# Expert outputs of a mixture-of-experts block: scatter-add into the residual rows in place of a slot array and a combining stage

**Trace summary.** The page is one execution under the profiler, slowest core; times in us unless marked ns, Lnnn a source line. Parts: engine busy times, 40 slices in busy tenths (PEclk is TensorE's granted clock), DMA queues, the critical chain, the costliest instruction groups (busy, mean ns, idle before and its releaser), DMA issues. The chain is left out here.

```text
span 2742.0 us, 33301 instructions
## 1 busy us (share of the span) xinstructions
PE 2425.7 (88%) x11014; PEld 1966.3 (72%) x11015; DVE 1632.9 (60%) x1870; ACT 1193.7 (44%) x1284; POOL 374.4 (14%) x588
## 2 busy tenths in 40 slices
PE   7999999999999789867999993999999899998830
PEld 6788787878788667756888882788887677786630
DVE  5679668676856356546345335554446766557756
ACT  4566565645555322213112212444445656456632
POOL 3043315230500000000000001000000000100024
PEclk8999999999999899988999995999999999999975
DMA  7585666756464889967455425664668977779759
GB/s 130 149 213 161 185 189 199 217 164 177 141 178 139 261 218 274 279 186 225 150 184 185 134 77 192 223 244 154 243 217 318 323 262 263 292 274 327 289 199 365
DMA packets 476276, 589.73 MB, mean 215 GB/s; under 512 B 50832, under 2 KB 314000, under 8 KB 474640
## 3 DMA queue, kind: packets, MB, share of 16 engines
q1 hardware_dynamic: 430208, 425.93, 51.0%
q10 hardware_dynamic: 33712, 119.71, 11.1%
q0 software_dynamic: 12256, 42.80, 4.8%
HBM read 452.96 MB, written 135.41 MB: 215 GB/s over the span
## 5 line engine op out<-in xcount | busy, mean ns | idle before, releaser
L74 PE MATMUL a_ps<-h_hi,ring_hi 128*128 128x512 f32 x1152 | 457.1, 397 | 11.3 <-DVE ring_lo L124 9.1
L76 PE MATMUL a_ps<-h_hi,ring_lo 128*128 128x512 f32 x1152 | 452.0, 392 | 0.0
L75 PE MATMUL a_ps<-h_lo,ring_hi 128*128 128x512 f32 x1152 | 451.3, 392 | 0.0
L124 DVE TENSOR_TENSOR ring_lo<-ring_raw,ring_hi 128x1024 fp32r<-128x1024 f32 x208 | 255.1, 1231 | 226.2 <-ACT ring_hi L117 226.0
L2070 DVE TENSOR_TENSOR w_in_lo<-w_in_raw,w_in_hi 128x2048 fp32r<-128x2048 f32 x128 | 287.6, 2289 | 55.8 <-ACT w_in_hi L2000 55.8
L117 ACT CAST ring_hi<-ring_raw 128x1024 fp32r<-128x1024 f32 x208 | 217.1, 1044 | 218.7 <-PE s_ps_b L76 148.8
L74 PEld LDWEIGHTS a_ps<-h_hi,ring_hi 128*128 128x128 f32 x1152 | 218.1, 189 | 63.1 <-DVE ring_lo L124 11.6
L2000 ACT CAST w_in_hi<-w_in_raw 128x2048 fp32r<-128x2048 f32 x128 | 237.5, 1906 | 44.0 <-PEq L1629 27.4
L76 PEld LDWEIGHTS a_ps<-h_hi,ring_lo 128*128 128x128 f32 x1152 | 217.8, 189 | 47.1
L75 PEld LDWEIGHTS a_ps<-h_lo,ring_hi 128*128 128x128 f32 x1152 | 218.4, 190 | 44.9
L74 PE MATMUL e_ps_g<-w_in_hi,e_xt_hi 128*128 (+1 forms) x376 | 157.8, 420 | 52.1 <-DVE w_in_lo L2070 42.9
(11 more groups left out here) (387 smaller groups left out, 4685.7 us busy)
## 6 DMA issues: line engine op xcount, KB each, us to landing
ring_raw<-in_w_in_dram SPq DMA_DIRECT2D x144, 512.0 KB, 4.6
w_in_raw<-in_expert_w_gate_dram SPq DMA_DIRECT2D x32, 2048.0 KB, 8.4
w_in_raw<-in_expert_w_up_dram SPq DMA_DIRECT2D x32, 2048.0 KB, 13.8
w_down_raw<-in_expert_w_down_dram ACTq DMA_DIRECT2D x31, 2048.0 KB, 13.7
y_slots<-e_y ACTq DMA_DIRECT2D x47, 512.0 KB, 4.9
y_slots<-a_none SPq DMA_DIRECT2D x33, 512.0 KB, 6.1
ring_raw<-in_w_lru_out_dram SPq DMA_DIRECT2D x32, 512.0 KB, 5.9
ring_raw<-in_w_s_out_dram SPq DMA_DIRECT2D x32, 512.0 KB, 4.6
```

What stands on the lines that cost most here:

```text
L74: nc.tensor.matmul(out, l_hi, r_hi, start=start, stop=False)
L75: nc.tensor.matmul(out, l_hi, r_lo, start=False, stop=False)
L76: return nc.tensor.matmul(out, l_lo, r_hi, start=False, stop=stop)
L124: self.nc.vector.tensor_tensor(self.lo[:, slot, :, :], self.raw[:, slot, :, :], self.hi[:, slot, :, :].bitcast(F32), ALU.subtract).then_in ...
```

**Starting point.**

| what | value |
|---|---|
| median of three runs | 2749.65 us (2744.98 to 2753.09) |
| profiled execution, its own time | 2743.75 us |
| its span | 2742.0 us |
| busy: PE, VectorE, ScalarE, GpSimd | 2425.7, 1632.9, 1193.7, 374.4 us |
| moved over DMA | 589.73 MB, mean 215 GB/s |
| zero fills of the slot array (front stage) | 33 of 512 KB |
| stores of y to the slot array | 47 shown, 512 KB, median 4.9 us to landing (2.7 to 9.6) |
| gathers of the expert stage | 48, median 8.3 us to landing |
| a short VectorE step of placement (128 by 64) | 0.2 us |
| square, VectorE pass over a 128 by 1024 tile, last stage | 1.06 us (with its read of the sum 1.2), 1.3 us |

**Task.**

```python
    gate = p_g * (top_p / jnp.sum(top_p, axis=-1, keepdims=True))
    expert_id = g_idx[:, None] * EXPERTS_PER_GROUP + top_i.astype(jnp.int32)
...
    def expert_block(args):
        tok, wt, e = args
        xb = h_pad[tok]
        y = (jax.nn.silu(xb @ w_gate[e]) * (xb @ w_up[e])) @ w_down[e]
        return y * wt[:, None].astype(y.dtype)
...
    out = jnp.zeros((n_tok + 1, d), h.dtype).at[slot_tok].add(y.reshape(-1, d).astype(h.dtype))[:n_tok]
...
        x = x + hierarchical_moe(rms_norm(x, norm_ffn[l]), router_group_w[l], router_group_b[l], ...)
    return rms_norm(x, norm_final)
```

**Change tried.** The slot array, its fills and its stores go. Placement computes for each slot also the row of its gate and the row of x2 that it belongs to (an empty slot gets one of 128 spare rows behind x2), and the gates are stored to memory. In the expert stage GpSimd gathers the 128 gates of a tile beside its rows, ScalarE scales y by them while it copies it out of PSUM, and GpSimd adds the 128 scaled rows to x2 with one indirect transfer that accumulates. It waits for each such transfer before the next one, and ScalarE waits for it before it writes y again. The last stage loads x2, takes the norm and stores. The comment lines in the diff name the functions.

```diff
 # front(): fills of the slot array go, one tile of zero rows is stored behind x2
-                def fill_slots(k):
-                    for t in range(FIRST_FILLED + 2 * (k - 4), FIRST_FILLED + 2 * (k - 3)) if k >= 4 else ():
-                        if t <= MAX_TILES:
-                            sp.dma_start(d["y_slots"][t * P:(t + 1) * P, :].rearrange("p (a d) -> p a d", d=P),
-                                         none[:, :].unsqueeze(1).to_broadcast([P, D_MODEL // P, P])).then_inc(filled, 16)
+                        sp.dma_start(d["x2"][SEQ:SEQ + P, :].rearrange("p (a d) -> p a d", d=P),
+                                     none[:, :].unsqueeze(1).to_broadcast([P, D_MODEL // P, P])).then_inc(stored, 16)
...
 # place_tokens(): gates to memory, three indices for each slot
+                sp.wait_ge(steps, ALL_STEPS)
+                sp.dma_start(d["gate_tab"].rearrange("(p n) o -> p (n o)", p=P),
+                             keep["gates"][:, :, :].rearrange("p t k -> p (t k)")).then_inc(weights.gates_stored, 16)
...
-                step(ts_(idf[:, :], ps_i[:, 0, :], float(P), -1.0, ALU.mult, ALU.add))
-                step(tt_(idf[:, :], idf[:, :], ps_i[:, 1, :], ALU.add))
-                step(ts_(keep["ids"][:, 0:MAX_TILES], idf[:, :], 0.0, None, ALU.max))
+                step(ts_(idf[:, 0, :], code, -0.5, 0.5, ALU.add, ALU.mult))
+                step(ts_(idf[:, 0, :], idf[:, 0, :], magic, None, ALU.add))
+                step(ts_(idf[:, 0, :], idf[:, 0, :], magic, None, ALU.subtract))
+                step(stt_(idf[:, 1, :], idf[:, 0, :], float(P), lane, ALU.mult, ALU.add))
+                step(ts_(of(TOKEN), idf[:, 1, :], -1.0, 0.0, ALU.add, ALU.max))
+                step(ts_(idf[:, 2, :], lane, float(N), None, ALU.mult))
+                step(tt_(idf[:, 2, :], idf[:, 2, :], code, ALU.add))
+                step(ts_(of(GATE_ROW), idf[:, 2, :], -float(N), 0.0, ALU.add, ALU.max))
+                step(ts_(idf[:, 3, :], idf[:, 1, :], 0.0, None, ALU.is_equal))
+                step(stt_(idf[:, 3, :], idf[:, 3, :], row[:, 2:3], idf[:, 1, :], ALU.mult, ALU.add))
+                step(ts_(of(SUM_ROW), idf[:, 3, :], -1.0, None, ALU.add))
...
 # run_experts(), GpSimd
+                pool.sem_inc(y_free, 1)
+                pool.wait_ge(weights.gates_stored, 16)
 
                 def gather(t):
 
                     if not isinstance(t, int) or t > 0:
                         pool.wait_ge(turned, t + 1)
+                        pool.wait_ge(gate_in, 16 * t)
+                        nc.gpsimd.tensor_copy(gate_of[:, bass.ds(t - 1, 1)], gate_row[:, :]).then_inc(gate_kept, 1)
+                        pool.wait_ge(gate_kept, t)
...
                     nc.gpsimd.indirect_dma_start(out=xg[:, :], out_offset=None, in_=d["h2"],
-                                                 in_offset=bass.IndirectOffsetOnAxis(ap=idc[:, :], axis=0)).then_inc(x_in, 16)
+                                                 in_offset=bass.IndirectOffsetOnAxis(ap=idc[:, TOKEN:TOKEN + 1], axis=0)).then_inc(x_in, 16)
+                    nc.gpsimd.indirect_dma_start(out=gate_row[:, :], out_offset=None, in_=d["gate_tab"],
+                                                 in_offset=bass.IndirectOffsetOnAxis(ap=idc[:, GATE_ROW:GATE_ROW + 1], axis=0)).then_inc(gate_in, 16)
+                def add_rows(t):
+
+                    nc.gpsimd.tensor_copy(sum_row[:, :], ids[:, bass.ds(t, 1), SUM_ROW:SUM_ROW + 1].rearrange("p a c -> p (a c)")).then_inc(row_done, 1)
+                    pool.wait_ge(row_done, t + 1)
+                    pool.wait_ge(y_out, t + 2)
+                    pool.sem_inc(order, 1)
+                    nc.gpsimd.indirect_dma_start(out=d["x2"], out_offset=bass.IndirectOffsetOnAxis(ap=sum_row[:, :], axis=0),
+                                                 in_=y[:, :], in_offset=None, compute_op=ALU.add).then_inc(summed, 16)
+                def rows_added(t):
+                    pool.wait_ge(summed, 16 * t + 16)
+                    pool.sem_inc(y_free, 1)
...
-                with pool.Fori(0, tiles(pool) - 1) as t:
-                    gather(t + 2)
+                gather(2)
+                last_two = pool.value_load(keep["tile_end"][0:1, N_EXPERTS + 1:N_EXPERTS + 2], min_val=N_EXPERTS - 2, max_val=MAX_TILES - 3)
+                with pool.Fori(0, last_two) as t:
+                    gather(t + 3)
+                    add_rows(t)
+                    rows_added(t)
+                with pool.Fori(last_two, tiles(pool)) as t:
+                    add_rows(t)
+                    rows_added(t)
...
 # run_experts(), ScalarE
                 def take_y(t):
                     act.wait_ge(y_made, t + 1)
-
-                    act.wait_ge(y_sent, 16 * t + 16)
-                    nc.scalar.copy(y[:, :], ps_y[:, :]).then_inc(y_out, 1)
-
-                def store_y(t):
-                    act.wait_ge(y_out, t + 2)
-                    act.dma_start(d["y_slots"][bass.ds(t * P, P), :], y[:, :]).then_inc(y_sent, 16)
+                    act.wait_ge(gate_kept, t + 1)
+                    act.wait_ge(y_free, t + 1)
+                    nc.scalar.activation(y[:, :], ps_y[:, :], ACT.Copy, scale=gate_of[:, bass.ds(t, 1)]).then_inc(y_out, 1)
...
 # the last stage, norm_out(): GpSimd without gathers, ScalarE and VectorE
                 def square(t):
-                    act.wait_ge(combined, made(t))
-                    nc.scalar.activation(sq[:, t % 2, :], xt[:, t % DEEP, :], ACT.Square, accum_out=sst[:, t % DEEP, 0:1]).then_inc(squared, 1)
+                    act.wait_ge(x_in[t % DEEP], 16 * (t // DEEP + 1) + (16 if t % DEEP == 0 else 0))
+                    if t >= 2:
+                        act.wait_ge(squared, t - 1)
+                    nc.scalar.activation(sq[:, t % 2, :], xt[:, t % DEEP, :], ACT.Square, scale=1.0 / math.sqrt(D_MODEL), accum_out=sst[:, t % DEEP, 0:1]).then_inc(squared, 1)
...
                 square(0)
+                square(1)
                 for t in tiles:
-                    if t + 1 < TOK_TILES:
-                        square(t + 1)
+                    if t + 2 < TOK_TILES:
+                        square(t + 2)
                     store(t)
...
-                def head(t):
-                    b = t % DEEP
-                    dve.wait_ge(x_in[b], 16 * (t // DEEP + 1) + (16 if b == 0 else 0))
-                    dve.wait_ge(y_in[b], 32 * (t // DEEP + 1))
-                    step(stt_(xt[:, b, :], yg[:, b, 0, :], keep["gates"][:, t, 0:1], xt[:, b, :], ALU.mult, ALU.add))
-                    stt_(xt[:, b, :], yg[:, b, 1, :], keep["gates"][:, t, 1:2], xt[:, b, :], ALU.mult, ALU.add).then_inc(combined, 1)
-                    step.n += 1
...
-                    stt_(o[:, t % 2, :], xt[:, b, :], sst[:, b, 2:3], gain[:, :], ALU.mult, ALU.mult).then_inc(done, 1)
...
+                    nc.vector.scalar_tensor_tensor(o[:, t % 2, :], xt[:, b, :], sst[:, b, 2:3], gain[:, :], ALU.mult, ALU.mult).then_inc(done, 1)
...
-    "x2": ((SEQ, D_MODEL), F32),
+    "x2": ((SEQ + P, D_MODEL), F32),
     "h2": ((SEQ, D_MODEL), F32),
-    "y_slots": (((MAX_TILES + 1) * P, D_MODEL), F32),
+    "gate_tab": ((2 * SEQ, 1), F32),
```

More of the change, by code:

```diff
@@ L235, in front @@
         INPUTS = 16 * 11
-        FIRST_FILLED = 2 * SEQ // P
-        filled = sem("filled")
-        STORES = 2 * CBS
+        STORES = 2 * CBS + 1
         x_at = lambda t: tab[:, t - 2, :, :].rearrange("p q m -> p (q m)") if t in (2, 3) else xin[:, t % 2, :]
@@ L360, in _ @@
                     constants(k)
-                    fill_slots(k)
                     if k == UNITS - 2:
@@ L377, in _ @@
                 sp.wait_ge(y_sent, 32 * UNITS)
-                sp.wait_ge(filled, 16 * (MAX_TILES + 1 - FIRST_FILLED))
             @block.tensor
@@ L1583, in place_tokens @@
         COUNT_STEPS = 25
+        ALL_STEPS = 62
         PART_TILES = T // LANE_PARTS
@@ L1617, in place_tokens @@
         lane_is, tile_is, tok_at, tok_high = weights.lane_is, weights.tile_is, weights.tok_at, weights.tok_high
-        row = sb("row", [P, 2])
-        idf = sb("idf", [P, MAX_TILES])
+        row = sb("row", [P, 3])
+        idf = sb("idf", [P, 4, MAX_TILES])
         past = sb("past", [P, E - 1])
@@ L1642, in _ @@
                 nc.gpsimd.iota(row[:, 1:2], pattern=[[1, 1]], base=1, channel_multiplier=1, **loose).then_inc(consts, 1)
-                pool.wait_ge(consts, 9)
+                nc.gpsimd.iota(row[:, 2:3], pattern=[[1, 1]], base=SEQ + 1, channel_multiplier=1, **loose).then_inc(consts, 1)
+                pool.wait_ge(consts, 10)
                 nc.gpsimd.memset(within[:, :, 0:1], 0.0).then_inc(consts, 1)
@@ L1648, in _ @@
                                         base=0, pattern=[[1, P]], channel_multiplier=-1).then_inc(consts, 1)
-                pool.wait_ge(consts, 12)
+                pool.wait_ge(consts, 13)
                 nc.gpsimd.tensor_tensor(tri[:, :], tri[:, :], ones[:, :], ALU.subtract).then_inc(consts, 1)
```

(72 more changed lines are left out.)

**Forecast.** The prediction took TensorE to bound the expert stage and transfers the last stage. From 2749.65 us it summed -24 (last stage), +7 (last scatter), +4 (placement), -2 (fills), +2 (crowding) to about 2736 us, range 2714 to 2760.

**Effect.** Change in run time: -1.1%.

The changed kernel takes 2716.6 us (median of four runs, 2715.91 to 2720.17) against 2751.37 us before (median of four). The ratio of the runs is 0.9886, 95% interval 0.9862 to 0.991, so 1.1% faster; the two medians by themselves give 0.9874. Thirteen later runs of the kernel before had a median of 2747.88 us (2739.36 to 2751.29). The pair of traces differs by 27.6 us of span (2742.0 and 2714.4), near the lower end of the 25 to 38 us that the interval stands for; the profiled execution of before (2743.75 us) was one of its shorter ones.

A forecast was written before the change was run, and what follows sets the result against it.

The forecast's parts named there:

- what bounds the stages: Expert stage bounded by TensorE (PE busy 878 of 942 us), last stage by transfers (DMA engines 87% busy at 340 GB/s).
- The feared case: Expert stage: accumulating transfer over 20 us, longer than a tile, 2 us on each of 48 tiles, near 2830 us; slower 0.16.
- what is given back: Costs set against the last stage's saving: plus 7 us for the last scatter and plus 4 us in placement.
- a transfer of 10 us in place of a store of 3 us: Before the last stage: a scatter that reads and adds replaces the last tile's plain store, plus 7 us.
- Placement with its extra steps and the store of the gates: Ahead of the first gather: some ten VectorE steps of 0.2 us and a gate store, plus 4 us.
- The 33 zero fills: Fills in a stage bounded by TensorE; their removal was forecast at minus 2 us.
- The 2 us allowed for crowding in the expert stage: Expert stage: a scatter of 10 to 14 us ends inside a tile of 19.6 us; plus 2 us allowed.
- the size of the last stage: Last stage without gathers and two VectorE passes: about 74 us instead of 98, 24 us saved.
- the term for a turn of three tiles in the last stage: Last stage: load, square (1.2 us), scale (1.3 us) and store fill three tile intervals, 12 us, or 4 us a tile.
- the load of 4.3 us that was read as a lone one: A 512 KB load taken as uncrowded, behind the last stage's estimate of about 4.5 us per load and store.

**Why the prediction named the right stage and undersized its gain.**

**The main cause.** The kernel became faster because its last stage shrank from 98.25 to 62.60 us, by 35.65 us, more than the whole difference of the two traces (27.6 us). Before, that stage moved a load, two gathers and a store of 512 KB for each of 16 tiles. With the gathers alone taken out of the kernel before, the stage took 79.0 us (the whole kernel 2728.4 us, ratio 0.9932); with the two VectorE passes that add alone taken out it took 89.8 us (2736.12 us, ratio 0.9963) and moved 418 GB/s in its middle. So the transfers were the first limit. The next one under it was a load and VectorE's three passes of 1.28 us for every two tiles, 8.58 us. The change takes the gathers and two of the passes away, and that is worth more than the two separate gains of 19.2 and 8.5 us. What the other edits of that stage add (squares two tiles ahead, a 0.7 us pass over the gain gone) was not tried apart.

**Right: what bounds the stages.** The prediction held that the expert stage is bounded by TensorE and the last stage by transfers. TensorE was busy 877.6 us in the expert stage before and 877.4 us after, and the stage kept its length (934.6 and 934.0 us) though GpSimd issues two more indirect transfers for each tile. The feared case, an accumulating transfer longer than a tile, did not come: it landed in 7.8 us in the median and 13.3 us at most, while a tile takes 19.6 us, and only GpSimd waited for it. Whether the adding itself costs anything over a plain scatter was not tried.

**Right in the sum, partly by luck: what is given back.** The last accumulating transfer is not hidden by anything. From the copy of the last y to the first issue of the last stage it is 12.3 us instead of 4.2 us, plus 8.1 where plus 7 was forecast. The forecast had it as a transfer of 10 us in place of a store of 3 us. But the transfer landed in 6.3 us against the store's 2.7 us, so it accounts for 3.6 us alone. Another 3.65 us is the DRAIN, the instruction that ends the stage on GpSimd's queue, which now starts only when the transfer has landed, and for which the forecast has no term; 0.7 us is a later issue. What GpSimd does in the DRAIN is not shown. Placement with its extra steps and the store of the gates cost 2.9 us where 4 was forecast; this one repeats, as that stretch took 41.6 to 41.8 us in three kernels with the old placement and 44.25 to 44.60 us in three with the new one. Two terms are not resolved. The 33 zero fills were taken as 2 us, and the start of placement moved by 2.4 us, but in the three kernels with the fills it lay between 1659.95 and 1664.94 us. The 2 us allowed for crowding in the expert stage came out as -0.6 us, while that stretch took 934.2 to 938.3 us in the same three.

**Wrong: the size of the last stage.** The step that failed is the term for a turn of three tiles in the last stage: load, square, scale and store were added up to 12 us, 4 us a tile and 74 us for the stage. Measured were 3.33 us a tile and 62.6 us: 8.2 us to the first scale, 15 intervals of 3.33 us, and 4.4 us for the last scale and store. The pace makes up 10 of the 11.65 us that were missed. The chain was named rightly but for one member: in the trace of the changed kernel a turn is a load, a store and a scale, 10.4 us each over four turns, and the square is not in it. The load and the store came out at the size forecast, 4.5 and 4.6 us in the median against about 4.5. That is partly luck: the load of 4.3 us that was read as a lone one had three loads of x issued behind it within 2 us, and no row had a store at that time. Rounding made up another part, since 4.5 + 1.2 + 1.3 + 4.5 is 11.5 us and not 12.

What was wrong beyond that is adding such times up as if they were fixed costs. The explanation that the square lies beside the cycle because ScalarE issues a store at the square's start did not hold by itself: with the store held back until the square had ended, the stage took 64.0 us (the whole kernel 2716.92 us) and not the 68 to 73 us that fixed costs give, since the store then took 3.4 us instead of 4.6 us. With the store issued ahead of the square the load left the cycle, and the stage still took 61.05 us (2716.09 us) and not 56 to 60 us, since load and store rose to 5.0 and 5.2 us. A transfer's time in this stage depends on what it overlaps; the square's time is paid for by a shorter store. Why the three orders end within 3 us of one another is not shown beyond that.

**The sum.** The forecast's own terms add up to 2736.65 us, given as 2736. With the last stage at -35.65 us in place of -24, and the other terms as forecast (+7, +4, -2, +2), the sum would have been -24.65 us; the traces show -27.6 us. The timed ratio of 0.9886 is a little more, 31 us, with an interval of 25 to 38 us that holds the difference of the traces. No single term beside the last stage was off by more than 2.6 us.

**What to carry to other kernels.**

A combining stage that gathers what an earlier stage stored is paid at its full length, because no other stage runs beside it; doing the addition as a transfer under a stage that TensorE bounds left that stage's length as it was here, where a transfer took 13.3 us at most and a tile 19.6 us; what a longer one would cost was not tried. It cost 2.9 us in placement and 8.1 us at the stage's end, 3.6 us of them for the longer last transfer and 3.65 us for the DRAIN of GpSimd behind it. So look, too, at what the engine that takes over a step does after its last transfer. Before sizing such a stage, look for the second limit under the first: taking gathers or passes alone gave 19.2 and 8.5 us, the change with neither 35.65 us. A stage of few overlapping transfers is not sized by adding the times that the transfers had elsewhere. Here the bytes at the highest rate shown (1.05 MB at 418 GB/s) give a floor of 2.5 us a tile, the sum of fixed times gave 4 us, and the three orders tried took 3.23 to 3.41 us.

**What the runs showed of the hardware.**

The transfers can go faster than the 347 GB/s that the last stage of before had in the mean: with two VectorE passes taken out, the last stage moved 418 GB/s over 60 us, and a turn of three tiles with 6.29 MB took 15.09 us, which is 417 GB/s. The Trainium skill, page "DMA: Bandwidth & Descriptors", section "Specifications", gives a fabric ceiling of 435 GB/s, and this rate lies just under it. The same table gives an HBM limit of about 358 GB/s for one core, a stack's 716 GB/s over two cores; in this run, a kernel on one core in which each of these transfers has memory at one end, they went well above that, and the measurement decides.

A 512 KB store with little beside it landed in 2.6 us, the same store among loads in 3.4 to 5.2 us in the median, and among loads and gathers in 6.8 to 8.1 us. The Trainium skill, same page, section "Anatomy of one DMA — SWDGE (gpsimd) path", gives a fixed part of about 2.0 us and bytes at 436 GB/s, an estimate of 3.2 us for 512 KB; these stores were issued by ScalarE and not by GpSimd, and their shortest time is below that.

An indirect transfer that adds 128 rows of 4 KB to rows in memory landed in 7.8 us in the median (6.1 to 13.3) beside the loads of weights, where the gather of such rows took 7.9 us (4.1 to 10.1) in the same trace. GpSimd's DRAIN behind the last of them took 3.65 us in all three kernels that have such a transfer.
